# A two-layer decode kernel: head, tail, rotary swap and layer norm rearranged

## The edit

- Head: x is loaded first, one semaphore per group of rows; the constants are cut in two; the weight loads don't wait for x. Mean and variance by bn_stats and bn_aggr for the two full groups, on ScalarE for the eight sampled rows. Chunks leave PSUM on ScalarE (even) and VectorE (odd).
- Rotary: the halves of each head are swapped by four SBUF to SBUF copies of 32 partitions on GpSimd's DMA queue; the rotation matrix is gone.
- Norms: the residual is added straight from PSUM; the sums enter TensorE's order after one k of the raw product instead of four; ScalarE squares the mean; VectorE centres both halves; the shift by the bias is folded into the high and low parts, and the normalised activations themselves get it later.
- Tail: transposes chunk by chunk into six banks, copies on VectorE and ScalarE, stores by halves on the hardware queue.

```diff
@@ loads (SyncE)
-            sp.dma_start(cst[:, 0:C_ROT], A["consts"][:, 0:C_ROT]).then_inc(const_in, 16)
-            sp.dma_start(xin[:, 0, :], A["x_prompt"][0, 0:128]).then_inc(x_in, 16)
...
-            sp.dma_start(ptab[:, :], A["page_table"].rearrange("(a s) n -> a (s n)", a=1)).then_inc(x_in, 16)
-            sp.dma_start(cst[:, C_ROT:C_N], A["consts"][:, C_ROT:C_N]).then_inc(tables_in, 16)
-            sp.wait_ge(x_in, 64)
+            sp.dma_start(xin[:, 0, :], A["x_prompt"][0, 0:128]).then_inc(x_in[0], 16)
+            sp.dma_start(xin[:, 1, :], A["x_prompt"][0, 128:256]).then_inc(x_in[1], 16)
+            sp.dma_start(xin[0:NS, 2, :], A["x_sample"].rearrange("s t f -> (s t) f")).then_inc(x_in[2], 16)
+            sp.dma_start(cst[:, 0:C_CAUS], A["consts"][:, 0:C_CAUS]).then_inc(const_in, 16)
...
                 for i in range(3):
+                    if (l, i) == (0, 2):
+                        sp.dma_start(cst[:, C_CAUS:C_N], A["consts"][:, C_CAUS:C_N]).then_inc(tables_in, 16)
+                        sp.dma_start(ptab[:, :], ...).then_inc(table_in, 16)
                     cols(T_KV + i, w_in, OFF_KV + i * 256)
@@ GpSimd
+                for i in range(6):
+                    src = qT[:, i, :] if i < 4 else kvT[:, 2 * (i - 3), :]
...
+                    for h in range(2):
+                        pool.dma_start(qS[64 * h:64 * h + 32, i, :], src[64 * h + 32:64 * h + 64, :]).then_inc(swap_in[i].sem, 16)
+                        pool.dma_start(qS[64 * h + 32:64 * h + 64, i, :], src[64 * h:64 * h + 32, :]).then_inc(swap_in[i].sem, 16)
...
-                    nc.gpsimd.tensor_tensor(hT[:, 4:8, :], hT[:, 4:8, :], mu[:, None, :].to_broadcast([128, 4, NT]), ALU.subtract).then_inc(ln_cen.sem, 1)
@@ TensorE
-                        if k == 4 and sums is not None:
+                        if k == 1 and sums is not None:
                             sums()
...
-                    mm(b[:, 0:NT], cst[:, C_ROT:C_ROT + 128], src, start=True, stop=True).then_inc(tb.ready, 1)
...
-                        wait(q_rot.sem, q_rot.at(l, 2))
+                        wait(q_rot.sem, q_rot.at(l, 6))
...
                 gate_chunk(0)
...
                 for i in range(4):
-                    rotate(i)
-                    if i < 2:
-                        small_part(2 + i)
-                    rows_tr(i)
-                    if i % 2 == 1:
-                        gate_chunk(1 + i // 2)
-                rows_tr(4)
-                rows_tr(5)
+                    small_part(i)
+                for i in range(3):
+                    rows_tr(2 * i)
+                    rows_tr(2 * i + 1)
+                    if i < 2:
+                        gate_chunk(1 + i)
@@ ScalarE
                 def norm(i, vb):
                     act.wait_ge(sc.ready, sc.filled(l, f"ln{i + 1}m"))
+                    A_(musq, sc.bank(f"ln{i + 1}m")[:, 0:NT], ACT.Square, scale=1.0 / D).then_inc(ln_musq.sem, 1)
...
-                        A_(hT[:, c, :], hT[:, c, :], ACT.Identity, bias=lv[:, vb + c:vb + c + 1]).then_inc(h_ready.sem, 1)
                         if i == 0:
-                            A_(h_hi[:, c, :], hT[:, c, :], ACT.Copy).then_inc(h_hi_d.sem, 1)
+                            A_(h_hi[:, c, :], hT[:, c, :], ACT.Identity, bias=b).then_inc(h_hi_d.sem, 1)
...
-                    evac(f"out{i}", yb[:, i % 2, :])
@@ VectorE
+            def stats(g):
+                dve.wait_ge(x_in[g], 16)
+                for a in range(2):
+                    V.bn_stats(bnb[:, g, a, :], xin[:, g, 512 * a:512 * a + 512]).then_inc(ini["sum"], 1)
...
+                V.bn_aggr(xst[:, g, 0:2], bnb[:, g, :, :].rearrange("p a n -> p (a n)")).then_inc(ini["cen"], 1)
...
+                def rotated(i, n):
+                    dve.wait_ge(swap_in[i].sem, swap_in[i].at(l, 64))
+                    link(V.tensor_tensor(tmpA[:, :], qS[:, i, :], sin, ALU.mult))
+                    V.tensor_tensor(dst, src, cos, ALU.mult).then_inc(q_mul.sem, 1)
...
+                    V.tensor_tensor(dst, dst, tmpA[:, :], ALU.add).then_inc(q_rot.sem, 1)
...
                 if l == 0:
                     split_lo(l, T_Q + 2)
+                    dve.wait_ge(tables_in, 16)
+                    rotated(0, 1)
+                    rotated(1, 2)
                 split_lo(l, T_Q + 3)
...
+                def norm(i, vg, vb, first):
+                    dve.wait_ge(sc.ready, sc.filled(l, f"ln{i + 1}v"))
+                    dve.wait_ge(ln_musq.sem, ln_musq.at(l, i + 1))
+                    link(V.scalar_tensor_tensor(rs, sc.bank(f"ln{i + 1}v")[:, 0:NT], 1.0 / D, musq, ALU.mult, ALU.subtract))
...
+                    V.tensor_tensor(hT[:, 0:4, :], hT[:, 0:4, :], bc(mu, 4), ALU.subtract).then_inc(sc.done, 1)
+                    if i == 0:
+                        split_lo(l, T_M1 + 1)
+                    elif l + 1 < LAYERS:
+                        split_lo(l + 1, T_Q + 1)
...
+                        if c == 2:
+                            V.tensor_tensor(hT[:, 4:8, :], hT[:, 4:8, :], bc(mu, 4), ALU.subtract).then_inc(ln_cen.sem, 1)
...
+                            V.scalar_tensor_tensor(lo[:, c - 2, :], hT[:, c - 2, :], b, hi[:, c - 2, :], ALU.add, ALU.subtract).then_inc(lo_d.sem, 1)
@@ the end
+            for c in range(KD):
+                pe.wait_ge(h_ready.sem, LAYERS * 16 + c + 1)
+                for g, (c0, m) in enumerate(TG):
+                    ins = tr(last[c // 4][g][0:m, 128 * (c % 4):128 * (c % 4) + 128], hT[:, c, c0:c0 + m], 0, 128)
...
+                sp.dma_start(O["y_prompt"][0].rearrange("(g p) f -> p g f", p=128)[:, :, 512 * half:512 * half + 512],
+                             xin[:, 0:2, 512 * half:512 * half + 512]).then_inc(y_out, 16)
```

More of the change, by code:

```diff
@@ L45 @@
 OFF_GQ, OFF_GK, OFF_GV, OFF_LR, OFF_GR, OFF_MG = 1304, 1560, 1816, 2328, 2344, 2856
-C_ID, C_ONE, C_ROT, C_CAUS, C_TRI, C_MID, C_AFT, C_GM = (128 * i for i in range(8))
-C_COS = 1024
+C_ID, C_ONE, C_EPS = 0, 128, 256
+C_CAUS, C_TRI, C_MID, C_AFT, C_GM = (264 + 128 * i for i in range(5))
+C_COS = C_GM + 128
 C_SIN = C_COS + NT
@@ L99 @@
 STORES = 13
-LINKS = (229, 34)
+LINKS = (227, 34)
 def build(nc, A, O):
@@ L138, in build @@
                 + [f"m1_{i}" for i in range(4, 32)] + [f"m2_{i}" for i in range(8)])
-    t_plan = (["q2", "q3", "vec", "rope4", "rope5"] + sum([[f"rope{i}", f"kvt{i}"] for i in range(4)], []) + ["kvt4", "kvt5"]
+    t_plan = (["q2", "q3", "vec"] + [f"kvt{i}" for i in range(6)]
               + sum([[f"pairs{s}", f"keys{s}"] for s in range(NS)], []) + [f"glt{i}" for i in range(6)] + ["gate", "kcmp"] + [f"vcmp{i}" for i in range(3)]
@@ L317, in build @@
         xst = sb("xst", [128, 3, 4])
+        bnb = sb("bnb", [128, 2, 2, 6])
         fsb = sb("fsb", [128, 4, 2])
@@ L329, in build @@
         const_in, tables_in = sem("const_in"), sem("tables_in")
-        x_in = sem("x_in")
+        x_in = [sem(f"x_in{g}") for g in range(3)]
+        table_in = sem("table_in")
+        y_out = sem("y_out")
         lnv_in = sem("lnv_in")
@@ L341, in build @@
         stored = sem("stored")
-        ini = {n: sem("in_" + n) for n in ("tr", "trc", "sum", "cen", "sq", "var", "rs", "sc", "zero")}
+        ini = {n: sem("in_" + n) for n in ("tr", "trc", "sum", "cen", "sq", "var", "rs", "sc", "zero", "even", "odd", "row", "half")}
         dve_link = Steps(sem("dve_link"), 0)
@@ L360, in build @@
         q_rot = Steps(sem("q_rot"), 6)
+        q_mul = Steps(sem("q_mul"), 6)
+        swap_in = [Steps(sem(f"swap_in{i}"), 64) for i in range(6)]
         gla_silu = Steps(sem("gla_silu"), 1)
@@ L411, in build, with res_at @@
         TG = [(0, 128), (128, 128), (256, NS)]
+        def res_at(l, i, c):
+            return acc.done, acc.emptied(l, f"{('out', 'm2_')[i]}{c}")
         def raw_done(i, c):
@@ L423, in build @@
         updates_at = {3: 0, 4: 1, 5: 2, 6: 3}
+        last = [(tb.banks[0], tb.banks[1], ob.banks[0]), (acc.banks[0], acc.banks[1], ob.banks[1])]
+        TR_HEAD = 9
         block = ctx.enter_context(nc.Block())
@@ L506, in _ @@
                 sp.wait_ge(acc.ready, acc.filled(l, "kv5"))
+                if l == 0:
+                    sp.wait_ge(table_in, 16)
                 for s in range(3):
@@ L530, in _ @@
                     load(T_M2 + i, [(t8(T_M2 + i), w2m[i % 4, :, :, (i // 4) * 256:(i // 4) * 256 + 256])])
+            for half in range(2):
+                sp.wait_ge(ini["row"], half + 1)
+                sp.wait_ge(ini["half"], 2 * half + 1)
+                sp.dma_start(O["y_prompt"][0].rearrange("(g p) f -> p g f", p=128)[:, :, 512 * half:512 * half + 512],
+                             xin[:, 0:2, 512 * half:512 * half + 512]).then_inc(y_out, 16)
+            sp.wait_ge(ini["half"], 4)
+            sp.dma_start(O["y_sample"].rearrange("s t f -> (s t) f"), xin[0:NS, 2, :]).then_inc(y_out, 16)
+            sp.wait_ge(y_out, 48)
         parts_of = {**{T_Q + i: 4 for i in range(2)}, **{T_CMP + i: 2 for i in range(2)}, **{T_UP + i: 3 for i in range(4)}}
```

(169 more changed lines are left out.)

100 lines of the change are left out of this document (33 added, 67 removed).

## The computation

```python
def layer_norm(x, g, b):
    mu = jnp.mean(x, -1, keepdims=True)
    var = jnp.mean(jnp.square(x - mu), -1, keepdims=True)
    return (x - mu) * lax.rsqrt(var + EPS) * g + b

def rope(x, pos):                       # on q (8 heads of 64) and two of the six k/v slots
    x1, x2 = x[..., :half], x[..., half:]
    return jnp.concatenate([x1 * cos - x2 * sin, x2 * cos + x1 * sin], axis=-1)

hp, hs = layer_norm(x_prompt, ln_in_g, ln_in_b), layer_norm(x_sample, ln_in_g, ln_in_b)
for l in range(2):
    y, kv_rows, win_new, gla_s = token_mixer(h, ...)     # z = x @ w_in, attention, gated linear attention
    h = layer_norm(DN_ALPHA * h + y, ln1_g, ln1_b)
    f = jnp.square(jax.nn.relu(h @ mlp_w1)) @ mlp_w2
    h = layer_norm(DN_ALPHA * h + f, ln2_g, ln2_b)
```

## The kernel as it stood

| | |
|---|---|
| time, median of 3 runs | 1036.33 us (1032.68 to 1039.95) |
| profiled execution's own time | 1034.41 us |
| its span | 1032.6 us |
| TensorE matmul busy | 938.9 us (91%) |
| VectorE busy | 693.8 us (67%) |
| ScalarE busy | 510.2 us (49%) |
| GpSimd busy | 152.8 us (15%) |

### Profiler output for the unedited kernel

How to read it: one execution, slowest core, us unless ns; L and a number is a source line. 1 busy time by engine, 2 the same in 40 slices (tenths; PEclk the granted TensorE clock), 3 DMA queues, 4 the chain that set the end, 5 groups by cost and what they waited for, 6 DMA issues and landing times.

```text
span 1032.6 us, 18815 instructions
## 1 busy us (share of the span) xinstructions
PE 938.9 (91%) x7547; PEld 867.6 (84%) x7547; DVE 693.8 (67%) x1305; ACT 510.2 (49%) x1024; POOL 152.8 (15%) x208
## 2 busy tenths in 40 slices
PE   4999898988898999999989899898989979999993
PEld 3977687877797999999987878787779979999992
DVE  5467667777778787455586766866857878754434
ACT  6422335454565766444462343555455577553432
POOL 4010820000114000001150172100010500000111
PEclk9999998999999999999999999999999989999996
DMA  9777751223455456565768595223245535555521
GB/s 247 202 204 180 182 204 42 83 82 83 121 166 165 126 169 198 166 195 173 186 186 221 153 225 186 72 83 83 57 114 163 163 123 181 186 175 193 168 78 42
DMA packets 159224, 155.55 MB, mean 151 GB/s; under 512 B 21282, under 2 KB 154754, under 8 KB 159074
## 3 DMA queue, kind: packets, MB, share of 16 engines
q1 hardware_dynamic: 155634, 142.44, 47.6%
q0 software_dynamic: 3504, 11.91, 3.8%
HBM read 149.27 MB, written 9.24 MB: 154 GB/s over the span
## 4 chain that ended last, share of the span: by engine, by line
PE 67%; DVE 20%; ACT 6%; issue 4%; SPq 2%; DMA 1%; POOL 0%; DVEq 0%; ACTq 0%
PE acc L716 16%; PE acc L717 16%; PE acc L718 16%; DVE wlo L1629 3%; PE sc L878 3%; PE acc L693 3%; PE tr L658 2%; DVE wlo L1688 1%; DVE st L1871 1%; PE acc L732 1%; ACT whi L1229 1%; PE sc L923 1%; PE acc L734 1%; PE acc L733 1%; DVE big_parts L2134 1%
## 5 line engine op out<-in xcount | busy, mean ns | idle before, releaser
L1629 DVE TENSOR_TENSOR wlo<-wt,whi 128x1024 fp32r<-128x1024 f32 x176 | 212.5, 1245 | 91.4 <-ACT whi L1229 90.2
L1229 ACT ACTIVATE whi<-wt 128x1024 fp32r<-128x1024 f32 x176 | 176.7, 1048 | 80.1 <-PE acc L718 70.5
L716 PE MATMUL acc<-big_parts,whi 128*128 128x264 f32 x704 | 200.8, 285 | 1.0 <-DVE wlo L1629 0.6
L717 PE MATMUL acc<-big_parts,whi 128*128 128x264 f32 x704 | 199.7, 284 | 0.0
L718 PE MATMUL acc<-big_parts,wlo 128*128 128x264 f32 x704 | 199.5, 283 | 0.0
L718 PE MATMUL acc<-x_parts,wlo 128*128 128x264 f32 x528 | 153.5, 291 | 0.0
L716 PEld LDWEIGHTS acc<-big_parts,whi 128*128 128x128 f32 x704 | 132.7, 188 | 2.3 <-DVE wlo L1629 1.5
L717 PEld LDWEIGHTS acc<-big_parts,whi 128*128 128x128 f32 x704 | 132.7, 188 | 0.1
L718 PEld LDWEIGHTS acc<-big_parts,wlo 128*128 128x128 f32 x704 | 132.1, 188 | 0.0
L716 PE MATMUL acc<-h_parts,whi 128*128 128x264 f32 x416 | 118.2, 284 | 0.4 <-ACT onT L1270 0.4
L717 PE MATMUL acc<-h_parts,whi 128*128 128x264 f32 x416 | 117.9, 283 | 0.0
(11 more groups left out here) (381 smaller groups left out, 1877.0 us busy)
## 6 DMA issues: line engine op xcount, KB each, us to landing
wt<-in_mlp_w SPq DMA_DIRECT2D x64, 1024.0 KB, 5.3
wt<-in_w_in SPq DMA_DIRECT2D x34, 1024.0 KB, 5.5
wt<-in_w_out SPq DMA_DIRECT2D x8, 1024.0 KB, 5.1
BIG<-in_cache_nsa_kv SPq DMA_DIRECT2D x24, 256.0 KB, 4.8
wt<-in_w_in SPq DMA_DIRECT2D x16, 256.0 KB, 4.6
wt<-in_w_nsa_up SPq DMA_DIRECT2D x16, 256.0 KB, 3.9
wt<-in_w_gla_up SPq DMA_DIRECT2D x8, 512.0 KB, 4.9
out_win_kv_sample<-in_cache_win_kv POOLq DMA_DIRECT2D x2, 2040.0 KB, 12.9
```

The costliest lines, as they stand in the source:

```text
L716: mm(bank[:, 0:NT], w[0](k0 + k, n), hi(k0 + k), start=(first and k == 0), stop=False)
L717: mm(bank[:, 0:NT], w[0](k0 + k, n), lo(k0 + k), start=False, stop=False)
L1229: A_(whi[hi_buf(t)][:, 4 * a:4 * a + 4, :], wt[slot_of(l, t)][:, 1024 * a:1024 * a + 1024].rearrange("p (k n) -> p k n", k=4), ACT.Copy).t ...
L1629: V.tensor_tensor(wlo[slot_of(l, t)][:, 4 * a:4 * a + 4, :], wt[slot_of(l, t)][:, 1024 * a:1024 * a + 1024].rearrange("p (k n) -> p k n", ...
```

## Expected

TensorE, busy 91% of the span, bounds the kernel; only its waits and own work count. Head 6, rotary 10, norms 7.5 and tail 7.5 sum to 31, less 3 is 28 off 1036.3: 1008 us, range 999 to 1022.

## Measured

Change in run time: -1.4%.

The changed kernel took 1022.88 us (median of 4 runs, 1021.25 to 1023.90) against 1037.94 us for the kernel before beside it: a ratio of 0.9863, 95% interval 0.9828 to 0.9899. That is 15 us off where 28 were forecast. The profiled execution's span is 1020.8 us against 1032.6.

A forecast was written before the change was run, and what follows sets the result against it.

The forecast's parts named there:

- Rotary, forecast 10 us off: Rotary stages: swaps replace six matrix turns per layer, saving about 5 us per layer with the waits, 10 for both.
- six turns through the matrix: Rotary stage: each turn costs TensorE about 0.65 us, six per layer, 3.9 us per layer.
- the two waits that it read off: Rotary stage: VectorE's work there makes TensorE wait 0.65 and 1.58 us.
- the last pair must land while TensorE does about 10 us of other products: Rotary stage: condition on the 24 small transfers a layer that replace the matrix turns.
- I take off 3 for swaps that land late.: Rotary swaps: allowance of 3 us for late landing, taking the summed gain from 31 to 28 us.
- strongest way to the other side: Rotary: late swaps hold weight splits, TensorE stalls some 15 us per layer, 1038 us; within 1% 0.06, slower 0.03.
- the two causes that it gave for late copies: Rotary: swaps queue behind GpSimd's parameter loads and the 1 MB weight loads.
- Head, forecast 6 us off: Head: cheaper statistics, chunks also leaving on VectorE and unblocked weight loads bring the first product 6 us sooner.
- the start near 15 us: Head: first product expected near 15 us, against 21.22 before.
- Norms, forecast 7.5 us off: Three inner norms: square to ScalarE, GpSimd's part gone, VectorE carrying more; 2.5 us per norm, 7.5 in all.
- Tail, forecast 7.5 us off: Tail: shorter chain about 2.5 us, chunkwise transposes and two-engine copies 3, early half store by hardware queue 2.
- the 2.5 us forecast: Tail: the shorter norm chain gives about 2.5 us.

## Review

### Why the prediction was wrong, and what it had right

**Main cause of the outcome.** The kernel got faster by 15 us, from 1037.9 to 1022.9, through its head, norms and tail, and its largest forecast term, the rotary swaps, gave nothing, because VectorE runs in order and its rotary multiplications, waiting for copies that landed late, stood ahead of the weight splits that TensorE needed next. With only those multiplications moved behind the splits, all copies kept, the kernel took 1010.8 us instead of 1022.9; with only layer 0's moved, 1015.6; with the rotation matrix put back, 1019.2.

**Rotary, forecast 10 us off, measured about 0.** The saving to be had was about rightly sized. The forecast counted six turns through the matrix of 0.65 us per layer, and about 1 us of waits; with the multiplications placed late, the kernel with copies is 8.3 us faster than the one with the matrix, and TensorE is busy 5.8 us less (930.8 against 936.6). One of the two waits that it read off, 1.58 us at 575.28, isn't the rotary stage's: it is there in both layers of all kernels, 1.47 to 1.61 us. What failed is the step "the last pair must land while TensorE does about 10 us of other products", taken as the only deadline that the swaps have. It looked at the last pair, and there was enough time there. The pairs that cost are the early ones: query chunks 0 and 1 in layer 0, where VectorE idled 5.62 us and TensorE waited 3.41, and chunk 2 in layer 1, 4.76 and 6.31 us. Their results weren't needed for another 10 us and more; what was needed was the split behind them. The step lacked the question which other work stands behind a new wait in the same engine's order.

**"I take off 3 for swaps that land late."** This was the term mis-sized. The blocking cost 12 us: the changed kernel against the one with the multiplications later, ratios to the kernel before of 0.9863 and 0.9748. The traces account for 9.1 of them in the two rotary stages. In layer 0 it is the wait of 3.41 us and 1.7 of slow clock behind it; in layer 1 the wait of 6.31 and 2.1 of slow clock, less a wait of 2.92 and 1.7 of slow clock that the later multiplications bring in their turn. The prediction's strongest way to the other side had the mechanism word for word (VectorE holds the next weight splits behind the swaps), but as a case to be thought unlikely, at 15 us per layer; it occurred at about 6 us per layer. Of the two causes that it gave for late copies, GpSimd's parameter loads and the weight loads, the first wasn't there: GpSimd's parameter and state loads had all been issued by 19.9 us in layer 0 and 519.3 in layer 1 and had landed by 29.3 and 528.0, and the first swap was issued at 30.57 and at 535.00, when its chunk was ready. What takes the time is four issues of 0.5 us per chunk, one after another, and 1.7 to 6.0 us to land. The Trainium skill, "DMA: Bandwidth & Descriptors", section "Anatomy of one DMA — SWDGE (gpsimd) path", puts the fixed cost of such a transfer at about 2.0 us; with the time that the page's fit adds for the bytes, a 33 KB copy would land in some 2.1 us, an estimate. The shortest here, 1.7 us, is near it, and the 4.96 us of the copy on the chain is not. The 16 DMA engines were busy 97% of the stretch from 19 to 43 us; that this other traffic made the copies late wasn't tested.

**Head, forecast 6 us off, measured 1.9.** The removed work was rightly named, but the start near 15 us was read off the statistics alone. VectorE first waited until 8.13 us to copy the transposed vectors, which come by two small loads; with the statistics put ahead of that copy the first product came at 17.75 us instead of 19.30. The 24 transposes still take from 11.92 to 16.5 us, and the first product then waits for ScalarE's queue, 2.75 us. By the program, its PSUM bank is free only after the fourth chunk has left, and that chunk stands on VectorE behind half a weight split. No run moved that split.

**Norms, forecast 7.5 us off, measured 7.0, or 4.6 with what they cost later.** The lead grew by 1.9, 3.2 and 1.9 us over the stretches that hold the three inner norms (1.9 us of layer 0's from 0.46 at 265 us to 2.34; 3.2 from 2.34 to 5.58; 1.9 from -0.55 at 760 us to 1.30). TensorE's wait behind the first norm fell from 5.82 to 1.33 us. VectorE's square of 2.70 us had run beside GpSimd's centring; without that neighbour, VectorE's operation of the same size takes 0.43. The kernel before shows both in itself: the square of its last norm started 0.04 us ahead of GpSimd's operation and took 0.43.

```profile
323.87 3.42 POOL L640 TENSOR_TENSOR hT<-hT,onT 128x1056 f32<-128x1056 f32 x1 [3.74 <-ACT onT L1542]
...
1010.39 0.43 DVE L2106 TENSOR_TENSOR onT<-onT 128x264 f32<-128x264 f32 x1 [1.23 <-ACT onT L1542]
1010.43 2.66 POOL L640 TENSOR_TENSOR hT<-hT,onT 128x1056 f32<-128x1056 f32 x1 [2.63 <-ACT onT L1542]
1010.85 0.43 DVE L2108 SCALAR_TENSOR_TENSOR onT<-sc,onT 128x264 f32<-128x264 f32 x1
1011.32 1.92 DVE L2110 TENSOR_SCALAR onT<-onT 128x264 f32<-128x264 f32 x1
```

The Trainium skill, "SBUF — State Buffer", section "Terms", describes a port pair that VectorE and GpSimd share and that one of them holds for a whole instruction; the traces agree, 2.70 us against 0.43, though not every VectorE operation is held up: the one at 1010.85, which reads one of its inputs from PSUM, took 0.43 in the midst of GpSimd's. A cost that wasn't foreseen: in the second norm ScalarE does eight bias shifts, 3.35 us, ahead of the next high part of a weight tile, and TensorE waits 2.38 us at 533.33 for the split made from it. All kernels with the new norm have this wait; it falls among the first products of layer 1, so the 7.0 us leave it out.

**Tail, forecast 7.5 us off, measured about 9.** From the last main product to the end of the span it is 24.6 us before and 15.6 after. The norm gave more than the 2.5 us forecast, since beside GpSimd's centring a VectorE operation had taken 1.92 us that now takes 0.30.

The forecast's sum without the 3 us allowance was 31. With the blocking taken away, the kernel came to 1035.59 - 1010.82 = 24.8 us off; the head's missing 4 us and the norms' missing 3 make up most of what is left.

### What to carry to other kernels

When work is moved off TensorE to a DMA, the new wait lands in some engine's order. Ask first what stands behind it there, and put the waiting instruction after everything with an earlier deadline; its own deadline being far away is the reason it can go there, and doesn't protect what stands behind it. In a trace, when TensorE waits for a weight split that itself shows no idle time, look further up in the splitting engine's order for the instruction that did wait.

### What the runs showed that was not expected

- A wait costs more than its length: after waiting 3.41 us TensorE's products followed at 0.22 us instead of 0.12. The granted clock was 0.51, the lower of its two levels, over 43.9 to 47.3 us, and 0.52 over 551.5 to 556 behind the wait of 6.31; at half speed these cost about 1.7 and 2.1 us. The kernel with the multiplications later has 1.00 over 42.9 to 62 us, but 0.51 over 551.9 to 555.3, behind its wait of 2.92. The record isn't exact on such stretches: over 19 to 43 us it says 1.00 for the changed kernel and 0.93 for the other, although the first products, up to about 23 us, follow at 0.22 us in both.
- The low clock also falls where nothing was changed: from 226 to 230 us it was 1.00 before and 0.74 in the changed kernel, and the changed kernel's lead of 2.0 us shrank to 0.5 there. TensorE was fully busy in that stretch in both (4.00 of 4 us); before it, in 223 to 226 us, it was busy 0.66 us before the change and 2.64 after. What set the clock there wasn't tested. It puts an error of one or two us on any reading of a lead at one point.
- Copies of 32 partitions and 33 KB, all alike, landed in 1.7 to 6.0 us.
